# A hybrid attention and gated-linear-attention layer: running sums on VectorE, column groups, tokens transposed by DMA, and another order at a block's end

## The chip, the cores and the metric

The kernel runs on 8 cores of one Trainium2 chip. Each core takes one sequence of the batch, with no traffic between cores, and runs the same program. The time is device microseconds of the slowest core. TensorE is called PE in the views, VectorE DVE, ScalarE ACT, GpSimd POOL and SyncE SP.

## The reference

One layer. The tokens (4096 of width 1024 for each sequence, behind 16 learned meta tokens) go through a layer norm, one input projection to 2320 columns, two groups of heads, an output projection, a layer norm, a SwiGLU feed-forward of inner width 2816, and a last layer norm:

```python
h = layer_norm(jnp.concatenate([meta, x], axis=1), ln_in_g, ln_in_b)
proj = jnp.einsum('bld,de->ble', h, w_in) + b_in
q_s, k_s, v_s, q_g, k_g, v_g, r_g, g_lr = jnp.split(proj, cuts, axis=-1)
o_s = sliding_window_gqa(q_s, k_s, v_s, sinks)            # 8 heads, window 128, meta tokens always seen
gate_logit = jnp.einsum('blr,rk->blk', g_lr, w_gate_lr2) + b_gate_lr2     # rank 16 to 256
log_g = jax.nn.log_sigmoid(gate_logit.astype(jnp.float32)) / GLA_TAU
o_g = chunked_gla(q_g, k_g, v_g, log_g)                   # 4 heads, running sums of log_g within a chunk
o_g = rms_norm(o_g, gla_norm_g) * jax.nn.silu(r_g)
h = layer_norm(ALPHA * h + concat(o_s, o_g) @ w_out, ln1_g, ln1_b)
h = layer_norm(ALPHA * h + swiglu(h), ln2_g, ln2_b)       # meta positions are dropped at the end
```

## The kernel before

The sequence is cut into 8 blocks of 512 tokens, and each block into 4 tiles of 128. One list of steps, `step_order`, is walked by every engine; each engine issues its own share of each step, in that order. A step is a triple of kind, block and index. The list interleaves block b+1's attention with block b's feed-forward:

- front of b+1 (`front_steps`): `k`, `vs`, `q`, `qg`, `kg`, `vg`, `rg` project the block's normed tokens, which lie transposed in HT0. `gl` is the low-rank gate: the 16 gate columns ride in `vs` (weights WVG, 144 wide), ACT copies them to GLT, and `gl` turns them with four float32 matmuls against an identity (L666). `lg` (L677) widens them to 256, ACT takes Exp and Ln (`lg`, `sp`), and `cu` (L689) forms running sums over 128 tokens by eight float32 matmuls with a triangle of -1/16. ACT turns the sums, from PSUM, into the decay factors EB1, EB2 and EBL, by which DVE scales `qg` and `kg`.
- tiles of b+1 (`tile_steps`), filled with `gg`/`gp` half-steps of block b's feed-forward (gate and up, 8 matmuls each, HT1 moving). `sc` scores one of two groups of heads against its own tile (L804), the one before (L806) and the 16 meta keys (L807, 128 stationary columns of which 16 count); `pv` is the weighted sum.
- end of b+1 (`end_steps`): the 22 `dn` steps of block b (8 matmuls each, L849) with, between them, the last tile's `ot` and `op`, the norms `n1`/`m1` of block b+1 and `ln`/`m0` of block b+2, and the turning of the normed tokens: `c0`/`c1` is an ACT copy to bfloat16 into one of two buffers HB (L891), `t0`/`t1` is eight PE transposes of 128x128 into one PSUM bank (L638) and an ACT copy to HT0 or HT1 (L908). The first `gg` of a block waits for `t1` of its tile 3, and the first front step for `t0` of its tile 3.

A norm is a first half on DVE (statistics, L1055 to L1063), one power on POOL (L556), and a last half on DVE (L1073).

Block 0's attention and block 1's start follow a list written by hand, `FIRST`. Weights pass through 5 slots WS of 512 KB (9 until block 2's tokens are loaded). In block 0 POOL's DMAs cast them from float32 and SP writes the bfloat16 copy back to DRAM; from block 1 on SP loads each chunk when the last step that read its slot is done. SP's queue takes its work in the order of the list, so what stands ahead of a load in the list is issued, and waited for, ahead of it. The second half of w_out and two norm tables are loaded by ACT's queue in block 0's `sp` step (L963, L965).

## Time and profile before

| | us |
|---|---|
| median of 3 runs | 1542.56 (1539.03 to 1543.17) |
| the profiled execution, its own time | 1540.13 |
| its span, slowest core | 1538.6 |
| the other cores' spans | 1531.9 to 1538.5 |
| PE busy | 1471.3 (96%) |
| DVE / ACT / POOL busy | 975.0 / 553.7 / 233.1 |
| mean share of the DMA engines | 39.0% in SP's queue, 12.2% in POOL's |

A row of the timeline has the start, the duration from that start to the end of the last of its instructions, the engine, the line, the operands and a count. Matmuls are pipelined, so a duration holds the way through the array once, and the time that a group takes from PE is the distance to the next group's start. Some matmul records are missing (15 for 16, 7 for 8). A float32 matmul leaves two records.

### The profile page before, as it was taken

The numbers are of one execution on the slowest core, as the hardware profiler recorded it, in microseconds if no ns is written. First come the engines' busy times: TensorE is split into PE (matmuls) and PEld (weight loads), VectorE is DVE, ScalarE is ACT, GpSimd is POOL, SyncE is SP. The second block draws the span as 40 slices with busy tenths as digits, with TensorE's granted clock in tenths as the row PEclk, the third lists the DMA queues.
The fourth block names the chain that finished last, engine by engine and source line by source line (L and its number), as shares of the span: only waits on it lengthen the run. The fifth ranks groups of instructions, "written<-read, shape, count | busy, mean of one in ns | idle before, by whom it ended". The sixth has DMA issues, their size and how long they took to land.

```text
span 1538.6 us, 27100 instructions; the slowest of 8 cores (1531.9 to 1538.6 us)
## 1 busy us (share of the span) xinstructions
PE 1471.3 (96%) x8996; PEld 799.8 (52%) x9162; DVE 975.0 (63%) x1736; ACT 553.7 (36%) x1066; POOL 233.1 (15%) x241
## 2 busy tenths in 40 slices
PE   4878999989999999999999999999999999999997
PEld 2545655546554564556545565455655456544443
DVE  6387466665676756667576666667567675762735
ACT  3276433333333523334333333335233343331110
POOL 4021111320111200112011111012011120110201
...
GB/s 179 232 215 60 151 219 216 196 192 218 155 104 123 168 206 107 110 127 182 192 100 109 129 192 179 110 110 164 198 127 108 117 187 138 102 110 143 197 167 110
DMA packets 65571, 236.47 MB, mean 154 GB/s; under 512 B 7294, under 2 KB 7678, under 8 KB 65304
## 3 DMA queue, kind: packets, MB, share of 16 engines
q1 hardware_dynamic: 54204, 193.79, 39.0%
q0 software_dynamic: 10368, 37.79, 12.2%
...
q8 instruction: 78, 1.28, 0.3%
...
## 4 chain that ended last, share of the span: by engine, by line
PE 88%; DMA 4%; issue 3%; DVE 3%; ACT 1%; POOL 1%; ACTq 0%; SPq 0%; DVEq 0%; POOLq 0%
PE PB L608 61%; PE PB L849 16%; DMA wd_s<-WS 2%; PE PB L638 1%; PE PB L804 1%; PE PB L806 1%; PE PB L807 1%; PE PB L689 1%; DMA WS<-w_fd 1%; PE PB L677 1%; DVE LNS L1056 1%; PE PB L820 1%; PE PB L823 0%; DVE TOK L1073 0%; PE PB L779 0%
## 5 line engine op out<-in xcount | busy, mean ns | idle before, releaser
L608 PE MATMUL PB<-HT,WS 128*128 128x512 bf16 x3091 | 714.6, 379 | 10.9 <-DMA WS<-gu_s 2.5
L608 PEld LDWEIGHTS PB<-HT,WS 128*128 128x128 bf16 x3200 | 306.7, 98 | 344.3 <-issue 6.0
L849 PE MATMUL PB<-WS,AT 128*128 128x512 bf16 x1291 | 294.8, 379 | 2.8 <-DMA WS<-w_fd 0.2
L556 POOL TENSOR_TENSOR LNS<-LNS,C 128x1 f32<-128x1 f32 (+1 forms) x97 | 140.5, 1449 | 899.2 <-DVE LNS L1060 899.1
L1044 ACT ACTIVATE SGF<-PB 128x512 f32<-128x512 f32 x176 | 105.0, 597 | 365.0 <-PE PB L608 342.2
L1277 DVE SCALAR_TENSOR_TENSOR SGF<-SGF,PB 128x512 f32<-128x512 f32 x176 | 120.6, 685 | 164.9 <-ACT SGF L1044 163.9
L849 PEld LDWEIGHTS PB<-WS,AT 128*128 128x128 bf16 x1328 | 127.3, 98 | 148.4 <-issue 4.9
L1285 DVE SCALAR_TENSOR_TENSOR AT<-SGF,PB 128x512 bf16<-128x512 f32 x176 | 120.2, 683 | 41.7 <-PE PB L608 38.9
L1073 DVE SCALAR_TENSOR_TENSOR TOK<-TOK,LNS,LNC 128x1024 f32<-128x1024 f32 x95 | 121.7, 1282 | 31.0 <-POOL LNS L556 31.0
L908 ACT ACTIVATE HT<-PB 128x1024 bf16<-128x1024 bf16 x64 | 64.6, 1022 | 178.4 <-PE PB L638 178.4
L1063 DVE SCALAR_TENSOR_TENSOR TOK<-TOK,LNS,LNC 128x1024 f32<-128x1024 f32 x96 | 122.5, 1276 | 0.0
L608 PE MATMUL PB<-W_OUT,OT 128*128 128x512 bf16 x501 | 115.6, 381 | 2.1 <-ACT PT L1033 0.9
L608 PE MATMUL PB<-WS,HT 128*128 128x256 bf16 x896 | 102.8, 275 | 0.0
L1302 DVE SCALAR_TENSOR_TENSOR TOK<-TOK,PB 128x512 f32<-128x512 f32 x60 | 37.2, 682 | 95.8 <-PE PB L849 95.8
L608 PEld LDWEIGHTS PB<-WS,HT 128*128 128x128 bf16 x896 | 88.1, 99 | 15.1 <-issue 0.4
L1272 DVE SCALAR_TENSOR_TENSOR TOK<-TOK,PB 128x512 f32<-128x512 f32 x64 | 43.9, 687 | 73.7 <-PE PB L608 73.4
L608 PEld LDWEIGHTS PB<-W_OUT,OT 128*128 128x128 bf16 x512 | 50.1, 98 | 61.9 <-issue 4.3
L891 ACT ACTIVATE HB<-TOK 128x1024 bf16<-128x1024 f32 x64 | 66.5, 1050 | 35.8 <-DVE TOK L1073 35.8
L1033 ACT ACTIVATE PT<-PB 128x512 bf16<-128x512 f32 x64 | 38.0, 594 | 113.2 <-PE PB L804 109.7
L1055 DVE BATCH_NORM_STATS2 LNS<-TOK 128x6 f32<-128x512 f32 x92 | 63.4, 689 | 5.6 <-DVE TOK L1272 5.2
L1056 DVE BATCH_NORM_STATS2 LNS<-TOK 128x6 f32<-128x512 f32 x96 | 64.9, 676 | 0.4
L638 PE MATMUL PB<-C,HB 128*128 128x128 bf16 x512 | 40.1, 226 | 15.4 <-ACT HB L891 15.4
...
## 6 DMA issues: line engine op xcount, KB each, us to landing
WS<-gu_s SPq DMA_DIRECT2D x154, 512.0 KB, 3.5
WS<-wd_s SPq DMA_DIRECT2D x77, 512.0 KB, 3.3
WS<-wi_s SPq DMA_DIRECT2D x51, 512.0 KB, 4.6
TOK<-x SPq DMA_DIRECT2D x32, 512.0 KB, 8.6
out<-TOK POOLq DMA_DIRECT2D x28, 512.0 KB, 4.4
WS<-w_gu POOLq DMA_DIRECT2D x15, 512.0 KB, 12.9
gu_s<-WS SPq DMA_DIRECT2D x15, 512.0 KB, 12.8
WS<-w_fd POOLq DMA_DIRECT2D x11, 512.0 KB, 11.7
```

The costliest lines, as they stand in the source:

```text
L556: pool.tensor_tensor(out=L[:, 14:15], in0=L[:, 14:15], in1=C32[0:L.shape[0], C_NH:C_NH + 1], op=ALU.pow).then_inc(g_rs, 1)
L608: ins = pe.matmul(o, lhsT=l, rhs=r, start=(idx == 0), stop=(idx == n - 1))
L849: ins = pe.matmul(PB[own + j][:, :], lhsT=AT[:, fc, j * 128:(j + 1) * 128], rhs=W[:, w0:w0 + 512], start=(fc == 0), stop=(fc == NFC - 1))
L891: act.activation(out=HB[n % 2][:], in_=TOK[tok(b, i)][:], func=AF.Copy).then_inc(a_hb, 1)
L908: act.activation(out=dst[:, :, i * 128:(i + 1) * 128], in_=PH[bk[0]].rearrange("p (k t) -> p k t", k=8), func=AF.Copy).then_inc(a_ht, 1)
L1044: act.activation(out=SGF[i % 2][:], in_=PB[4 if i % 2 == 0 else 6][:, :], func=AF.Tanh, scale=0.5).then_inc(a_sg, 1)
L1055: dve.bn_stats(out=L[:, 0:6], in_=t[:, 0:512])
L1056: dve.bn_stats(out=L[:, 6:12], in_=t[:, 512:1024]).then_inc(d_ls, 1)
L1063: dve.scalar_tensor_tensor(out=t, in0=t, scalar=L[:, 12:13], in1=LNC[0:P, gain, :], op0=ALU.subtract, op1=ALU.mult).then_inc(d_lt, 1)
L1073: dve.scalar_tensor_tensor(out=t, in0=t, scalar=L[:, 14:15], in1=LNC[0:P, gain + 1, :], op0=ALU.mult, op1=ALU.add).then_inc(d_lo, 1)
L1277: dve.scalar_tensor_tensor(out=SGF[i % 2][:], in0=SGF[i % 2][:], scalar=1.0, in1=PB[4 + 2 * (i % 2)][:, :], op0=ALU.add, op1=ALU.mult).the ...
L1285: dve.scalar_tensor_tensor(out=AT[:, i, :], in0=SGF[i % 2][:], scalar=0.5, in1=PB[5 + 2 * (i % 2)][:, :], op0=ALU.mult, op1=ALU.mult).then ...
```

## The change

- **Tokens turned by DMA.** From block 1 on for `t1`, and from block 2 on for `t0`, the eight PE transposes, their PSUM bank and the ACT copy are replaced by one DMA transpose from HB to HT0 or HT1, issued by SP, which waits for the ACT copy to HB. Those are 28 + 24 = 52 of 64 steps. The ACT copy into a buffer HB then waits for the DMA that read it two copies earlier.
- **New end of a block.** `end_steps` puts all norms, copies and turns behind `dn` 13; the last eight `dn` steps follow with nothing between.
- **Scans.** `cu` has no matmul; eight scans on DVE (`tensor_tensor_scan`, 128 tokens each, in place in GE) form the sums, and ACT reads them from SBUF with scale -1/16.
- **Low-rank gate in column groups.** `vs` is 128 wide and shares k's weight chunk; `gl` is eight matmuls with 32 stationary columns and 512 moving ones, four of them in the four groups of 32 output partitions, twice. `lg` gives the gate with features on partitions, one float32 matmul of 512 columns for two of 256, and its weights sum the four groups.
- **Meta scores in column groups.** Both groups of heads are scored against the meta keys in the even `sc` step: two matmuls with 32 stationary columns in place of two with 128.
- **Loads moved.** The second half of w_out and two tables are issued by SP, behind three of block 1's token loads; `FIRST` has another order; the scratch of the squares has a buffer of its own, and OSB has four parts for two.

```diff
-    s = [(("k", b, 0), 1.8), (("vs", b, 0), 2.0), (("q", b, 0), 1.8), (("gl", b, 0), 0.5), (("q", b, 1), 1.8)]
+    s = [(("k", b, 0), 1.8), (("vs", b, 0), 2.0), (("gl", b, 0), 1.8), (("q", b, 0), 1.8), (("q", b, 1), 1.8)]
     s += [(("lg", b, 0), 1.0), (("lg", b, 1), 1.0), (("sp", b, 0), 0.0), (("q", b, 2), 1.8), (("q", b, 3), 1.8)]
-    s += [(("cu", b, 0), 1.0), (("cu", b, 1), 1.0)]
+    s += [(("cu", b, 0), 0.0), (("cu", b, 1), 0.0)]
...
-    s = [("c1", b, 0), ("c1", b, 1)] + d[0] + [("ot", b, 3), ("m1", b, 2)] + d[1] + [("op", b, 3), ("n1", b, 3)] + d[2]
-    s += d[3] + [("t1", b, 0)] + d[4] + [("m1", b, 3), ("c1", b, 2)] + d[5] + [("t1", b, 1)] + n0("ln", 0) + d[6] + d[7]
-    s += [("c1", b, 3), ("t1", b, 2)] + n0("m0", 0) + d[8] + n0("c0", 0) + d[9] + d[10] + [("t1", b, 3)] + n0("t0", 0) + d[11] + n0("ln", 1)
-    s += d[12] + n0("m0", 1) + d[13] + n0("c0", 1) + n0("ln", 2) + d[14] + d[15] + n0("t0", 1)
-    s += n0("m0", 2) + n0("ln", 3) + d[16] + n0("c0", 2) + d[17] + n0("m0", 3) + d[18] + n0("t0", 2)
-    s += d[19] + n0("c0", 3) + d[20] + d[21] + n0("t0", 3)
+    s = [("c1", b, 0), ("t1", b, 0), ("c1", b, 1), ("t1", b, 1)] + d[0] + [("ot", b, 3), ("m1", b, 2)] + d[1] + [("op", b, 3), ("n1", b, 3)]
+    s += d[2] + [("c1", b, 2), ("t1", b, 2)] + d[3] + n0("ln", 0) + d[4] + [("m1", b, 3)] + d[5] + [("c1", b, 3), ("t1", b, 3)] + n0("m0", 0)
+    s += d[6] + n0("ln", 1) + d[7] + n0("c0", 0) + n0("t0", 0) + d[8] + n0("m0", 1) + d[9] + n0("c0", 1) + n0("t0", 1) + d[10]
+    s += n0("ln", 2) + d[11] + n0("ln", 3) + d[12] + n0("m0", 2) + n0("c0", 2) + n0("t0", 2) + d[13] + n0("m0", 3) + n0("c0", 3) + n0("t0", 3)
+    for n in range(14, 22):
+        s += d[n]
...
-        ln00 c000 t000 m000 ln01 ln02 m001 c001 c002 c003 xl10 ln03 m002 m003 t001 xl11 t002 t003 ml00 lo00 km00 vs00 gl00
...
+        xl10 c000 ln00 t000 ln01 c001 t001 m000 m001 c002 xl11 ln02 c003 ln03 xl12 t002 t003 m002 m003 ml00 lo00 km00 gl00
...
+def by_dma(kind, b):
+
+    return b >= (2 if kind[1] == "0" else 1)
...
+        if kind in ("t0", "t1") and by_dma(kind, b):
+            k = 0
...
+        ONES = C32[:, C_MSK:C_MSK + 1].broadcast_to([128, 128])
+        GC = [GE[:, 2 * i:2 * i + 2, :].rearrange("p a b -> p (a b)").rearrange("p (j t) -> p j t", j=4) for i in range(2)]
...
+        def turned(on, n):
+
+            if n >= 12:
+                on.wait_ge(m_ht[n % 2], 16 * ((n - 12) // 2 + 1))
+            else:
+                on.wait_ge(a_ht, n + 1)
...
+                elif kind == "sp" and b == 0:
+                    on.wait_ge(a_ln, 4)
+                    for m in range(4):
+                        sp.dma_start(out=WOF[m][:], in_=w_out[1, :, m * 1024:(m + 1) * 1024]).then_inc(m_wof, 16)
+                    for m in range(2, 4):
+                        sp.dma_start(out=LNC[:, m, :], in_=lnv[m].partition_broadcast(128)).then_inc(m_lnc, 16)
...
+                elif kind in ("t0", "t1") and by_dma(kind, b):
+                    n = htn[("c" + kind[1], b, i)]
+                    dst = HT0 if kind == "t0" else HT1
+                    on.wait_ge(a_hb, n + 1)
+                    turn_to_free(on, kind, b)
+                    sp.dma_start_transpose(out=dst[:, :, i * 128:(i + 1) * 128], in_=HB[n % 2][:]).then_inc(m_ht[n % 2], 16)
...
-                elif kind == "gl":
-                    on.wait_ge(m_c32, 16)
-                    on.wait_ge(a_glt, 2 * b + 2)
+                    on.wait_ge(g_set, 5)
                     o = bank(bk[0], a_glr, b + 1)
-                    for j in range(4):
-                        ins = pe.matmul(o[:, j * 128:(j + 1) * 128], lhsT=GLT[:, j * 16:j * 16 + 128], rhs=IDF, start=True, stop=True)
+                    for r in range(2):
+                        for g in range(4):
+                            kk = 4 * r + g
+                            ins = pe.matmul(o[32 * g:32 * g + 32, :], lhsT=WGL[:, kk * 16:kk * 16 + 32], rhs=HT0[:, kk, :], start=(r == 0),
+                                            stop=(r == 1))
...
                 elif kind == "lg":
-                    on.wait_ge(m_wg2, 16)
+                    on.wait_ge(m_tab, 32)
                     on.wait_ge(a_glr, b + 1)
                     on.wait_ge(d_set, 3)
                     o = bank(bk[0], a_ge, 2 * b + i + 1)
-                    for m in range(2):
-                        ins = pe.matmul(o[:, m * 256:(m + 1) * 256], lhsT=GLR[:, (2 * i + m) * 128:(2 * i + m + 1) * 128],
-                                        rhs=WG2[:, :], start=True, stop=True)
...
-                elif kind == "cu":
+                elif kind == "cu" and b == 0 and i == 1:
                     on.wait_ge(m_c32, 16)
-                    on.wait_ge(a_sp, b + 1)
-                    o = bank(bk[0], a_cu, 2 * b + i + 1)
-                    for j in range(4):
-                        ins = pe.matmul(o[:, j * 128:(j + 1) * 128], lhsT=GE[:, j, i * 128:(i + 1) * 128], rhs=TRI,
-                                        start=True, stop=True)
-                    ins.then_inc(p_cu, 1)
-                    if b == 0 and i == 1:
-                        on.wait_ge(a_meta, A_META["sp"])
-                        o = bank(bk[1], a_meta, A_META["cu"])
...
                     on.wait_ge(a_meta, A_META["km"])
                     own = bank(bk[0], a_pt, n0 + 1)
                     prev = bank(bk[1], a_pt, n0 + 2) if t > 0 else None
-                    met = bank(bk[2], a_ptm, n + 1)
                     pe.matmul(own[:, :], lhsT=KST[:, k, 128 + 128 * j:256 + 128 * j], rhs=qv, start=True, stop=True).then_inc(p_sc, 1)
                     if t > 0:
                         pe.matmul(prev[:, :], lhsT=KST[:, k, 128 * j:128 + 128 * j], rhs=qv, start=True, stop=True).then_inc(p_sc, 1)
-                    pe.matmul(met[:, :], lhsT=KMF[:, 32 * t + 16 * k:32 * t + 16 * k + 128], rhs=qv, start=True, stop=True).then_inc(p_sc, 1)
+                    if k == 0:
+                        met = bank(bk[2], a_ptm, n + 2)
+                        for h in range(2):
+                            ins = pe.matmul(met[32 * h:32 * h + 32, :], lhsT=KMF[:, 32 * t + 16 * h:32 * t + 16 * h + 32],
+                                            rhs=QST[:, 4 * h:4 * h + 4, j * 128:(j + 1) * 128], start=True, stop=True)
+                        ins.then_inc(p_sc, 1)
...
                     on.wait_ge(d_set, 3)
-                    act.activation(out=GLR[0:16, :], in_=PB[bk[0]][0:16, :], func=AF.Identity, bias=bias(C_GLR, slice(0, 16)),
-                                   scale=1.0).then_inc(a_glr, 1)
+                    act.activation(out=GLR[:, :], in_=PB[bk[0]][:, :], func=AF.Identity, bias=bias(C_GLR),
+                                   scale=bias(C_GLS)).then_inc(a_glr, 1)
...
                 elif kind == "cu":
-                    on.wait_ge(p_cu, 2 * b + i + 1)
+                    on.wait_ge(d_cs, 2 * b + i + 1)
                     on.wait_ge(a_cu, 2 * b)
                     on.wait_ge(d_og, 4 * b)
                     if b > 0:
                         on.wait_ge(d_sbf, 4 * b + 1)
-                    src = PB[bk[0]]
-                    act.activation(out=EBL[:, b % 2, i, :], in_=src[:].rearrange("p (j c) -> p j c", j=4)[:, :, 127], func=AF.Exp)
-                    act.activation(out=EB1[:, i, :], in_=src[:, :], func=AF.Exp, bias=LN8, scale=1.0)
-                    act.activation(out=EB2[:, i, :], in_=src[:, :], func=AF.Exp, scale=-1.0).then_inc(a_cu, 1)
+                    src = GE[:, 2 * i:2 * i + 2, :]
+                    act.activation(out=EBL[:, b % 2, i, :], in_=GC[i][:, :, 127], func=AF.Exp, scale=-1.0 / 16.0)
+                    act.activation(out=EB1[:, i, :], in_=src, func=AF.Exp, bias=LN8, scale=-1.0 / 16.0)
+                    act.activation(out=EB2[:, i, :], in_=src, func=AF.Exp, scale=1.0 / 16.0).then_inc(a_cu, 1)
                     if b == 0 and i == 1:
                         on.wait_ge(p_meta, P_META["cu"])
...
+                    if k == 0:
+                        on.wait_ge(p_sc, ns + (3 if t > 0 else 2))
+                        on.wait_ge(d_set, NDSET)
+                        for h in range(2):
+                            on.wait_ge(p_pv, n - 1 + h)
...
+                elif kind == "cu":
+                    on.wait_ge(m_c32, 16)
+                    on.wait_ge(a_sp, b + 1)
+                    for j in range(4):
+                        ins = dve.tensor_tensor_scan(out=GC[i][:, j, :], data0=ONES, data1=GC[i][:, j, :], initial=0.0, op0=ALU.mult, op1=ALU.add)
+                    ins.then_inc(d_cs, 1)
                 elif kind == "qg":
                     on.wait_ge(p_qg, 2 * b + i + 1)
```

How the instructions stand, PE at the end of a steady block, before: `dn` is PB<-WS,AT, `op` is PB<-W_OUT,OT, and the transposes are PB<-C,HB.

```order
L849 MATMUL PB<-WS,AT 128x512 x16
L638 MATMUL PB<-C,HB 128x128 x8
L849 MATMUL PB<-WS,AT 128x512 x16
L638 MATMUL PB<-C,HB 128x128 x8
L849 MATMUL PB<-WS,AT 128x512 x24
L638 MATMUL PB<-C,HB 128x128 x16
L849 MATMUL PB<-WS,AT 128x512 x40
L638 MATMUL PB<-C,HB 128x128 x8
L849 MATMUL PB<-WS,AT 128x512 x24
L638 MATMUL PB<-C,HB 128x128 x8
L849 MATMUL PB<-WS,AT 128x512 x24
L638 MATMUL PB<-C,HB 128x128 x8
L608 MATMUL PB<-HT,WS 128x512 x32
```

The same place with the change:

```order
L814 MATMUL PB<-C,OGB 128x128 x4
L887 MATMUL PB<-WS,AT 128x512 x8
L646 MATMUL PB<-W_OUT,OT 128x512 x16
L887 MATMUL PB<-WS,AT 128x512 x160
L646 MATMUL PB<-HT,WS 128x512 x32
L646 MATMUL PB<-WS,HT 128x128 x32
```

The 64 transposes between `dn` steps are gone, and 20 `dn` steps stand in one piece ahead of the next block's work.

PE in the front, before: two feed-forward halves and `k`, then `vs` (128x144), `gl` (float32, 128x128, x4), `lg`, `cu` (PB<-C,GE).

```order
L608 MATMUL PB<-HT,WS 128x512 x32
L608 MATMUL PB<-WVG,HT 128x144 x32
L608 MATMUL PB<-HT,WS 128x512 x8
L666 MATMUL PB<-C,OGB 128x128 x4
L608 MATMUL PB<-HT,WS 128x512 x16
L677 MATMUL PB<-WG,GLR 128x256 x4
L608 MATMUL PB<-HT,WS 128x512 x24
L689 MATMUL PB<-C,GE 128x128 x8
L608 MATMUL PB<-HT,WS 128x512 x40
L608 MATMUL PB<-WS,HT 128x256 x32
L608 MATMUL PB<-HT,WS 128x512 x8
L608 MATMUL PB<-WS,HT 128x256 x64
```

With the change:

```order
L646 MATMUL PB<-HT,WS 128x512 x32
L646 MATMUL PB<-WS,HT 128x128 x32
L707 MATMUL PB<-HT,WGL 32x512 x8
L646 MATMUL PB<-HT,WS 128x512 x24
L718 MATMUL PB<-GLR,WG 128x512 x2
L646 MATMUL PB<-HT,WS 128x512 x64
L646 MATMUL PB<-WS,HT 128x256 x32
L646 MATMUL PB<-HT,WS 128x512 x8
L646 MATMUL PB<-WS,HT 128x256 x64
L646 MATMUL PB<-HT,WS 128x512 x8
```

`gl` (32x512 x8) stands ahead of `q`, and `cu`'s eight matmuls are gone.

SP's queue over the end of a steady block, before, with what each row waits for (p_gu and p_dn are done feed-forward steps, so freed slots):

```order
L455 DMA WS<-gu_s 128x2048 [waits p_gu] x13
L455 DMA WS<-wd_s 128x2048 [waits p_gu] x5
L455 DMA WS<-wd_s 128x2048 [waits p_dn] x6
L455 DMA WS<-gu_s 128x2048 [waits p_dn]
L455 DMA WS<-wi_s 128x1024 [waits p_dn]
L455 DMA WS<-gu_s 128x2048 [waits p_dn]
L455 DMA WS<-wi_s 128x2048 [waits p_dn] x2
```

With the change, from the third transpose of `t1` on:

```order
L535 DMA_TRANSPOSE HT<-HB 128x8x128 [waits a_hb]
L484 DMA WS<-wd_s 128x2048 [waits p_dn] x2
L535 DMA_TRANSPOSE HT<-HB 128x8x128 [waits a_hb]
L484 DMA WS<-wd_s 128x2048 [waits p_dn]
L535 DMA_TRANSPOSE HT<-HB 128x8x128 [waits a_hb,p_k,p_gl]
L484 DMA WS<-wd_s 128x2048 [waits p_dn]
L535 DMA_TRANSPOSE HT<-HB 128x8x128 [waits a_hb]
L484 DMA WS<-wd_s 128x2048 [waits p_dn]
L535 DMA_TRANSPOSE HT<-HB 128x8x128 [waits a_hb]
L484 DMA WS<-gu_s 128x2048 [waits p_dn]
L535 DMA_TRANSPOSE HT<-HB 128x8x128 [waits a_hb]
L484 DMA WS<-wi_s 128x2048 [waits p_dn]
```

Each transpose waits for ACT's copy (a_hb), and the weight loads behind it in this queue wait with it.

## Rows read from the trace of the kernel before

**Rows 1.** The page, busy time of an engine and its share of the span.

```profile
PE 1471.3 (96%) x8996; PEld 799.8 (52%) x9162; DVE 975.0 (63%) x1736; ACT 553.7 (36%) x1066; POOL 233.1 (15%) x241
```

**Rows 2.** Waits of PE: waiter, releaser, total us, times, longest.

```profile
PE PB L638 <- ACT HB L891: 15.4, 5, 6.1
PE PB L696 <- ACT HT L967: 5.2, 1, 5.2
...
PE PB L608 <- DMA WS<-gu_s: 2.5, 1, 2.5
PE PB L608 <- DMA WS<-wi_s: 2.5, 2, 2.0
```

**Rows 3.** Timeline of PE, end of a steady block.

```profile
652.17 3.62 PE L849 MATMUL PB<-WS,AT 128*128 128x512 bf16 x15
655.62 0.61 PE L638 MATMUL PB<-C,HB 128*128 128x128 bf16 x8
656.07 3.62 PE L849 MATMUL PB<-WS,AT 128*128 128x512 bf16 x16
```

**Rows 4.** Timeline of PE, front of the next block.

```profile
697.18 2.16 PE L608 MATMUL PB<-WVG,HT 128*128 128x144 bf16 x32
699.40 1.67 PE L608 MATMUL PB<-HT,WS 128*128 128x512 bf16 x7
700.91 1.05 PE L666 MATMUL PB<-C,OGB 128*128 128x128 f32 x8
701.80 3.62 PE L608 MATMUL PB<-HT,WS 128*128 128x512 bf16 x16
...
712.16 1.95 PE L689 MATMUL PB<-C,GE 128*128 128x128 f32 x16
713.94 8.80 PE L608 MATMUL PB<-HT,WS 128*128 128x512 bf16 x39
```

**Rows 5.** Timeline of PE around the only column-group matmuls, block 0's meta state.

```profile
76.25 0.27 PE L608 MATMUL PB<-AT,HT 128*128 128x256 bf16 x1
76.45 0.24 PE L739 MATMUL PB<-HT 16*64 16x128 bf16 x2
```

```profile
76.53 0.22 PE L739 MATMUL PB<-HT 16*64 16x128 bf16 x2
76.68 0.29 PE L746 MATMUL PB<-C,KTT 128*128 128x128 bf16 x2
```

**Rows 6.** Timeline of DVE, the same end: a norm's two halves, and four residual additions.

```profile
653.30 0.69 DVE L1055 BATCH_NORM_STATS2 LNS<-TOK 128x6 f32<-128x512 f32 x1 [0.17 <-DVE TOK L1272]
...
655.07 1.28 DVE L1063 SCALAR_TENSOR_TENSOR TOK<-TOK,LNS,LNC 128x1024 f32<-128x1024 f32 x1
656.94 1.29 DVE L1073 SCALAR_TENSOR_TENSOR TOK<-TOK,LNS,LNC 128x1024 f32<-128x1024 f32 x1 [0.59 <-POOL LNS L556]
...
668.03 2.48 DVE L1302 SCALAR_TENSOR_TENSOR TOK<-TOK,PB 128x512 f32<-128x512 f32 x4 [4.98 <-PE PB L849]
```

**Rows 7.** Timeline of ACT and its queue in block 0's gate chain.

```profile
44.25 5.87 ACTq L963 DMA_DIRECT2D TOK<-w_out  x1
...
54.86 0.41 ACT L967 ACTIVATE HT<-HT 16x256 f32<-16x256 f32 x1 [9.39 <-issue]
```

**Rows 8.** Windows: length, busy of PE, PEld, DVE, ACT, POOL; PEclk, DMA share, GB/s.

```profile
155.00:295.00 140.00, 139.01 (x852) 74.83 (x868) 85.11 (x158) 52.25 (x110) 27.02 (x39) 1.00 0.93 193
295.00:322.00 27.00, 26.65 (x156) 13.27 (x156) 15.90 (x25) 9.01 (x9) 6.02 (x6) 1.00 0.91 201
...
644.00:692.00 48.00, 47.65 (x271) 23.72 (x275) 29.67 (x46) 16.23 (x17) 7.29 (x5) 1.00 0.37 121
```

**Rows 9.** DMA: a queue's packets, MB and share; issues with KB and us to landing.

```profile
q1 hardware_dynamic: 54204, 193.79, 39.0%
...
WS<-w_fd POOLq DMA_DIRECT2D x11, 512.0 KB, 11.7
...
WS<-wi_s SPq DMA_DIRECT2D x6, 256.0 KB, 2.6
```

**Rows 10.** The page's costly groups: DVE's plain 512-column float32 operation, mean in ns.

```profile
L1277 DVE SCALAR_TENSOR_TENSOR SGF<-SGF,PB 128x512 f32<-128x512 f32 x176 | 120.6, 685 | 164.9 <-ACT SGF L1044 163.9
```

More of the change, by code:

```diff
@@ L453, in load_weights @@
                 src = {"wi": wi_s, "gu": gu_s, "wd": wd_s}[c.name][c.i]
-                n = 1024 if (c.name, c.i) == ("wi", 0) else 2048
-                sp.dma_start(out=WSV[c.slot][:, 0:n], in_=src[:, 0:n]).then_inc(m_ws[c.slot], 16)
+                sp.dma_start(out=WSV[c.slot], in_=src).then_inc(m_ws[c.slot], 16)
             def keep_weights(key):
@@ L622, in _ @@
                 if kind in ("k", "vs", "q", "qg", "kg", "vg", "rg", "gl"):
-                    on.wait_ge(a_ht, htn[("c0", b, 3)] + 1)
+                    for j in range(2, 4) if b > 1 else (3,):
+                        turned(on, htn[("c0", b, j)])
                 if kind == "lo":
-                    on.wait_ge(m_c16, 16)
+                    on.wait_ge(m_c16, 32)
                     on.wait_ge(a_meta, A_META["hb"])
@@ L643, in _ @@
                     o = bank(bk[0], a_k, 2 * b + 2)
-                    mm_group(o[:, :], [(W[:, kk * 128:kk * 128 + 128], HT0[:, kk, :]) for kk in range(8)]).then_inc(p_k, 1)
+                    mm_group(o[:, :], [(W[:, kk * 256:kk * 256 + 128], HT0[:, kk, :]) for kk in range(8)]).then_inc(p_k, 1)
                 elif kind == "km":
@@ L658, in _ @@
-                    if b == 0:
-                        o = bank(bk[2], d_meta, D_META["vs"])
-                        mm_group(o[0:16, 0:128], [(HMT[:, kk, :], WVG[:, kk, 0:128]) for kk in range(8)]).then_inc(p_meta, 1)
-                elif kind == "gl":
-                    on.wait_ge(m_c32, 16)
-                    on.wait_ge(a_glt, 2 * b + 2)
-                    o = bank(bk[0], a_glr, b + 1)
-                    for j in range(4):
-                        ins = pe.matmul(o[:, j * 128:(j + 1) * 128], lhsT=GLT[:, j * 16:j * 16 + 128], rhs=IDF, start=True, stop=True)
+                    W = weights(step)
@@ L675, in _ @@
                     o = bank(bk[0], a_ge, 2 * b + i + 1)
-                    for m in range(2):
-                        ins = pe.matmul(o[:, m * 256:(m + 1) * 256], lhsT=GLR[:, (2 * i + m) * 128:(2 * i + m + 1) * 128],
-                                        rhs=WG2[:, :], start=True, stop=True)
-                    ins.then_inc(p_lg, 1)
+                    pe.matmul(o[:, :], lhsT=WG2[:, i * 128:(i + 1) * 128], rhs=GLR[:, :], start=True, stop=True).then_inc(p_lg, 1)
                     if b == 0 and i == 1:
@@ L827, in _ @@
                     W = weights(step)
-                    on.wait_ge(a_ht, htn[("c1", b, 3)] + 1)
+                    for j in range(2, 4) if b > 0 else (3,):
+                        turned(on, htn[("c1", b, j)])
                     o = bank(4 + 2 * (i % 2), d_sg, n + 1)
@@ L891, in _ @@
                     act.activation(out=HB[n % 2][:], in_=TOK[tok(b, i)][:], func=AF.Copy).then_inc(a_hb, 1)
-                elif kind in ("t0", "t1"):
+                elif kind in ("t0", "t1") and not by_dma(kind, b):
                     n = htn[("c" + kind[1], b, i)]
@@ L961, in _ @@
                     if b == 0:
-                        for m in range(4):
-                            act.dma_start(out=WOF[m][:], in_=w_out[1, :, m * 1024:(m + 1) * 1024]).then_inc(m_wof, 16)
-                        for m in range(2, 4):
-                            act.dma_start(out=LNC[:, m, :], in_=lnv[m].partition_broadcast(128)).then_inc(m_lnc, 16)
                         on.wait_ge(a_meta, A_META["lg"])
@@ L1336, in lay_out @@
     wg2 = np.zeros((128, 256), np.float32)
-    wg2[0:16] = f("w_gate_lr2")[0]
+    for g in range(4):
+        wg2[32 * g:32 * g + 16] = f("w_gate_lr2")[0]
+        c32[32 * g:32 * g + 16, C_GLS] = 1.0
     wg2[16] = f("b_gate_lr2")[0]
```

214 lines of the change are left out of this document (105 added, 109 removed).

## The prediction

> **What bounds the kernel now.** The page's busy times come first: PE is busy for 1471.3 us, 96% of the span, DVE for 63%, ACT for 36% [rows 1]. So the time is the sum of what stands in PE's queue, plus the few places where PE waits. The waits of PE say where these are [rows 2]: for ACT's copy ahead of a transpose (15.4 us in five waits, at the start of the program), for ACT in block 0's gate chain (5.2 us), and for weights (2.5 and 2.5 us, at the end of block 0's feed-forward). In a steady block PE waits for nobody. A microsecond taken from PE's queue there is therefore a microsecond of the span, as long as nothing else gets late. The timeline of PE gives prices, read as the distance between the starts of two groups [rows 3, 4]. Two more views bound what can get late: DVE's work at the end of a block [rows 6] and the DMA engines' share [rows 8, 9].
>
> A unit first: 16 matmuls of 512 columns take from 652.17 to 655.62, 3.45 us, so 0.216 us each, 0.42 ns a column [rows 3]. A `dn` step or a feed-forward half-step of eight is 1.73 us.
>
> **Tokens turned by DMA.** A `t` step's eight transposes stand from 655.62 to 656.07: 0.45 us of PE [rows 3]. The lower end is that; the upper is the group's own duration, 0.61, which counts the way through the array. The next group starts at 0.45, so I take that. 52 steps go: 23.4 us (upper end 31.7). ACT loses 52 copies, which costs or gives nothing while PE leads.
>
> **Scans.** `cu` stood from 712.16 to 713.94, 1.78 us in each of 8 blocks [rows 4]: 14.2 us. DVE gets 8 scans a block. No scan is in the trace; one of 128 elements lies between a quarter of a plain 512-column operation, 0.17 us, and the whole of it, 0.685 [rows 10], so 1.4 to 5.5 us a block. They follow `sp` on ACT, and the norms and feed-forward products queued behind them on DVE wait with them; PE has `q` 2 and 3 (3.46 us) between the gate and its users, and DVE has 37% idle [rows 1]. I take nothing; if the cover fails it is at most 5.5 - 3.46, or 2 us a block.
>
> **Narrower `vs`.** 144 columns took 699.40 - 697.18 = 2.22 us [rows 4]. 16 columns fewer in 32 matmuls are 32 x 16 x 0.42 ns = 0.21 us, over 8 blocks 1.7 us.
>
> **Low-rank gate.** It stood from 700.91 to 701.80, 0.89 us [rows 4]. Eight matmuls of 512 columns are 2 x 0.216 = 0.43 us if four column groups run together, and 8 x 0.216 = 1.73 us if they do not. The trace has one place with column groups, two 64 wide [rows 5]: two matmuls start at 76.45 and two at 76.53. One after another, 128 columns each, the last would start 3 x 0.054 = 0.16 us after the first, and it starts at 0.08. So groups run together. But the place costs something at both ends: the matmul ahead has 256 columns from 76.25, done at 76.36, and the first in a group starts 0.09 us later; the last pair is done at 76.58 and the next whole matmul starts at 76.68, 0.10 later. I take 0.19 us for a visit. The gate is then 0.62 us and saves 0.27, over 8 blocks 2.2 us (3.7 with no price for the visit, a loss of 8.2 if nothing overlaps).
>
> **Meta scores.** For each of 32 tiles two matmuls, 0.43 us, become one pair, 0.216 + 0.19 = 0.41: 0.8 us in all, between a gain of 6.9 (32 x 0.216, no price for a visit) and a loss of 6.1 (32 x 0.19, no overlap).
>
> The Trainium skill's page "TensorEngine Tiling (Array Packing)", under Key Properties, says that tiles of one mode run in parallel and that a change of mode drains the engine. By its first half alone the two column-group edits would give 10.6 us in place of my 3.0; the drain speaks against the meta scores, which go in and out of the mode 32 times, and the trace agrees with it by the 0.09 and 0.10 us above.
>
> **Gate columns `lg`.** The same 1024 float32 columns in two matmuls for four: nothing. With all `q` and `k` work as before, PE's queue is shorter by 23.4 + 14.2 + 1.7 + 2.2 + 0.8 = 42.3 us.
>
> **The start.** ACT stood 9.39 us in its own queue issuing the w_out loads (the first took 5.87 us), and PE waited 5.2 us for the copy behind it [rows 2, 7]. SP now issues them: 5.2 us less. The ends are a gain of 9.4 and a loss of about as much, since those loads are now queued behind block 1's tokens and ACT needs them in the `rg` step; the rewritten `FIRST` moves much else, which I leave at nothing.
>
> **Block 0's end.** From 155 to 322 us the DMA engines are 93% and 91% busy with casts and write-backs, and behind it PE already waits for weights [rows 2, 8]. What PE saves there is not cashed: eight `t` steps, 3.6 us. And eight transposes join a full queue: 9% of some 44 us is 4 us of room. With 0.8 to 2 us of all engines for each (below) that is 2 to 12 us more. I take 8 in all.
>
> **The end of a steady block.** Here the last transpose must land before the front starts. Times are those of the block before [rows 3, 6]. `dn` 2 starts at 652.17, so `dn` 10 is done at 667.7, `dn` 21 at 686.7, and two half-steps later, at 690.2, `k` needs HT0. DVE starts at 653.3. A first half is 3.05 us (653.30 to 656.35), a last half 1.29. Three of each end at 666.3, the four residual additions of `dn` 10 (2.48) at 670.3, two more of each at 679.0, and ACT's copy a good microsecond later, 680.2. That leaves 10.0 us for the transpose. The nearest rows are a 256 KB load in SP's queue, 2.6 us to landing, and a casting DMA of POOL, 11.7 [rows 9]; same queue and same bytes speak for the first, so it is hidden. SP itself is held until 680.2, and behind the transpose stands the load of the slot freed by `dn` 13 at 672.9; its chunk is needed at 690.2, so it is late by 7 us and still in time.
>
> **Sum.** 42.3 + 5.2 - 8 = 39.5 us. From the profiled execution's 1540.1 us that gives 1500.6; the median of the runs stands 2.4 above that execution, so I name 1502.
>
> **Rivals.**
> - The transposes fill the DMA engines: slower. By bytes one costs 39.0% of 1538.6 us over 193.79 MB, times 0.26 MB: 0.81 us of all engines. By packets, if it is cut in 1024 rows of 256 bytes, each as dear as a mean packet (0.39 x 1538.6 x 16 / 54204 = 0.177 us), it costs 64 x 0.177 = 11.3 us [rows 9]. At the end of a steady block 63% of 44 us, less what PE no longer spends, is some 27 us free [rows 8], and four loaded slots of 3.45 us less one load's landing lend about 10 more: 37 / 8 = 4.6 us each. Above that every block pays eight times the excess. At 4.8 us the gain is gone; at 5.5 us it is 6 x 8 x 0.9 = 43 us, and block 0's end about 36, together 1580. Against it: the bytes are few, and I know no row of such a packet. Chance 0.13. "Advanced Engine Details and Errata" of the Trainium skill, X-Bar Transpose, says that such DMAs are as fast as plain ones, which would be the 0.81; no run so far shows it.
> - The wait of the last transpose is the new bound: a landing above 10.0 us, or a c-copy held by HB's reader, stalls PE in each of six blocks. With 11.7 us to landing and DVE some 1.3 late it is 3 us a block, 18 us: 1519. For it: DVE has no pause left in this stretch. Chance 0.15.
> - Column groups do not overlap with 32 columns: 8.2 + 6.1 lost in place of 3.0 won, 17.3 us: 1518. The one place with groups speaks against it, with other widths [rows 5]. Chance 0.10.
> - Better: no price for a visit (7.6) and nothing lost at block 0's end (8): 1485. Chance 0.12.
>
> **How the numbers follow.** The forecast, 1491 to 1511, gets 0.50. The range runs from 1484 to 1545: it takes in the better case, both middle rivals and the mild half of the slow one, and leaves out its worse half and a start that gains more than I see. A measurement of this kernel tells some 0.3% (4.6 us) from no change. Faster by more: 0.84, the four cases without a full DMA queue (0.87) less 0.03 for a mishap in each block that eats them; within: 0.05, that and the mild edge of the slow case; slower: 0.11, the rest of it.
>
> **What would show it.** In the profile after: PE busy near 1430 us, with no new releaser above a few us in its waits; `gl` and the meta pairs with starts a few ns apart and gaps near 0.1 us on both sides; the scans below 0.7 us; the transposes landing in less than 10 us, with the DMA share at the end of a steady block near 0.5; and PE's wait for weights after block 0 grown from 5 to about 13 us. Wrong would be: DMA share at 0.9 in steady blocks, PE waiting for HT0 or for weights in each, or gate matmuls 0.2 us apart.

## The result and the profile after

The changed kernel takes 1527.45 us, the median of 4 runs; the kernel before took 1541.53 beside it. The ratio is 0.9907, with an interval of 0.9893 to 0.992. Forecast were 1502 us, a gain of 39.5; the gain is 14. In some executions the cores of one or both dies show a lower granted clock and take longer (one of these four, 1553.33 us): the medians in this document count every execution, the ratios only the others. The profiled execution took 1525.12 us, its slowest core's span is 1523.6.

The page's busy times, to be held against [rows 1]:

```profile
PE 1445.8 (95%) x8586; PEld 740.0 (49%) x8586; DVE 991.6 (65%) x1799; ACT 509.7 (33%) x998; POOL 230.3 (15%) x242
```

PE's busy time fell by 25.5 us, but it now waits more. PE's waits and the two that stand behind them (waiter, releaser, total us, times, longest), to be held against [rows 2]:

```profile
ACT HB L932 <- DMA HT<-HB: 44.1, 8, 16.4
POOL WS L571 <- DMA wd_s<-WS: 35.1, 6, 16.0
PE PB L887 <- DMA WS<-w_fd: 16.7, 3, 9.2
PE PB L677 <- ACT HB L932: 11.6, 4, 4.7
PE PB L646 <- DVE QTZ L1187: 8.5, 6, 1.7
...
PE PB L646 <- DMA WS<-gu_s: 3.8, 1, 3.8
```

Two waits are new: 16.7 us for the float32 weights of the down projection (w_fd), all at block 0's end, and 8.5 us for DVE's scaled queries QTZ, about 1.4 us in each of six fronts. Block 0's end in the windows (columns as in [rows 8], clock, DMA share and GB/s last):

```profile
266.00:300.00 34.00, 23.99 (x102) 10.07 (x101) 18.75 (x29) 3.10 (x3) 4.85 (x6) 0.85 1.18 143
...
300.00:350.00 50.00, 38.78 (x181) 17.73 (x180) 19.55 (x32) 10.18 (x15) 6.25 (x9) 0.86 0.83 207
646.00:690.00 44.00, 43.68 (x208) 19.61 (x207) 28.72 (x45) 7.82 (x8) 7.28 (x5) 1.00 0.85 179
```

The DMA engines move less (143 GB/s; before, 193 to 201 in [rows 8]) at a share of 1.18. A share above 1 says that the records of packets overlap, so it measures time that packets spend in an engine, and I read it as holding their waiting too. PE idles, and its granted clock falls to a mean of 0.85 of the full 2.4 GHz: a second, smaller loss in the same stretch. SP's and PE's timelines there:

```profile
261.95 8.84 SPq L535 DMA_TRANSPOSE HT<-HB  x2
270.88 1.26 SPq L491 DMA_DIRECT2D wd_s<-WS  x2
...
286.24 13.74 SPq L535 DMA_TRANSPOSE HT<-HB  x1
300.08 0.52 SPq L491 DMA_DIRECT2D wd_s<-WS  x1
```

```profile
292.92 5.64 PE L887 MATMUL PB<-WS,AT 128*128 128x512 bf16 x16 [9.22 <-DMA WS<-w_fd]
...
313.10 12.70 PE L887 MATMUL PB<-WS,AT 128*128 128x512 bf16 x48 [6.68 <-DMA WS<-w_fd]
```

The issue of one transpose alone holds SP's queue for 13.74 us, and the write-back behind it, on which POOL's next cast waits, for as long. Behind each wait PE runs slowly at first: 16 matmuls take 5.64 us where [rows 3] has 3.62, and 48 take 12.70 for some 10.5. From 313.10 to 317.00 us the granted clock is 0.50, the lower level of 1.2 GHz, after a wait of 6.7 us, and from 318 on it is 1.00 again.

One step is a good ruler for where time went: `op` (PB<-W_OUT,OT), which stands once in each of a block's four tiles. Block 1's last and block 2's first, before and then after:

```profile
280.13 3.62 PE L608 MATMUL PB<-W_OUT,OT 128*128 128x512 bf16 x16
...
406.17 3.62 PE L608 MATMUL PB<-W_OUT,OT 128*128 128x512 bf16 x16
```

```profile
266.26 3.62 PE L646 MATMUL PB<-W_OUT,OT 128*128 128x512 bf16 x16
...
411.42 3.62 PE L646 MATMUL PB<-W_OUT,OT 128*128 128x512 bf16 x16
```

From one to the other it is 145.16 us, before 126.04; up to block 1's last the changed kernel is 13.9 us ahead. These two are meant by "`op` to `op`" below.

A steady block, whose end answers to [rows 3] and front to [rows 4]. In the kernel before, the first step behind `dn` 21 stood here:

```profile
690.27 7.07 PE L608 MATMUL PB<-HT,WS 128*128 128x512 bf16 x32
```

The changed kernel's rows, then its meta scores:

```profile
653.57 35.01 PE L887 MATMUL PB<-WS,AT 128*128 128x512 bf16 x160
688.42 7.07 PE L646 MATMUL PB<-HT,WS 128*128 128x512 bf16 x32
695.32 1.95 PE L646 MATMUL PB<-WS,HT 128*128 128x128 bf16 x32
697.20 0.61 PE L707 MATMUL PB<-HT,WGL 128*32 128x512 bf16 x8
697.75 5.35 PE L646 MATMUL PB<-HT,WS 128*128 128x512 bf16 x24
...
704.66 13.98 PE L646 MATMUL PB<-HT,WS 128*128 128x512 bf16 x64
719.93 0.27 PE L646 MATMUL PB<-WS,HT 128*128 128x256 bf16 x1 [1.29 <-DVE QTZ L1187]
```

```profile
737.57 0.38 PE L838 MATMUL PB<-QST,KST 128*128 128x512 bf16 x1
737.87 0.39 PE L842 MATMUL PB<-QST,KMT 128*32 128x512 bf16 x2
738.20 2.98 PE L646 MATMUL PB<-HT,WS 128*128 128x512 bf16 x13
```

Twenty `dn` steps run without a gap and the transposes are hidden. The column groups run together: `gl` takes 0.55 us. A meta pair starts 0.30 after the matmul ahead of it, and the matmul behind it 0.33 after the pair; between plain 512-column matmuls each of the two distances is 0.216. And DVE's timeline ahead of the wait:

```profile
709.91 0.69 DVE L1075 BATCH_NORM_STATS2 LNS<-TOK 128x6 f32<-128x512 f32 x1
...
713.55 1.28 DVE L1093 SCALAR_TENSOR_TENSOR TOK<-TOK,LNS,LNC 128x1024 f32<-128x1024 f32 x1 [0.59 <-POOL LNS L594]
714.75 0.68 DVE L1301 SCALAR_TENSOR_TENSOR SGF<-SGF,PB 128x512 f32<-128x512 f32 x1
715.35 2.63 DVE L1179 TENSOR_TENSOR_SCAN GE<-C,GE 128x128 f32<-128x128 f32 x8
718.26 3.06 DVE L1187 SCALAR_TENSOR_TENSOR QTZ<-PB,C,G 64x512 bf16<-64x512 f32 x4 [0.29 <-ACT G L995]
```

A norm of the block before, then the scans, then QTZ, with nearly no idle time.

### The profile page after: what moved, and what is told of

It is laid out like the page before. It is cut to its first block, busy times and chain, and to the rows that moved or that the text cites. A ratio compares the mean times of both kernels' runs of the same rounds, so it can differ in the third digit from the quotient of the medians.

```text
span 1523.6 us, 26039 instructions; the slowest of 8 cores (1516.9 to 1523.6 us)
## 1 busy us (share of the span) xinstructions
PE 1445.8 (95%) x8586; PEld 740.0 (49%) x8586; DVE 991.6 (65%) x1799; ACT 509.7 (33%) x998; POOL 230.3 (15%) x242
## 4 chain that ended last, share of the span: by engine, by line
PE 75%; DVE 10%; issue 5%; DMA 5%; POOL 3%; ACT 2%; DVEq 1%; SPq 0%; POOLq 0%; ACTq 0%
PE PB L646 52%; PE PB L887 16%; POOL LNS L594 2%; DMA HT<-HB 2%; DMA wd_s<-WS 2%; DVE LNS L1076 1%; DVE LNS L1075 1%; DVE TOK L1093 1%; DVE AT L1309 1%; PE PB L836 1%; DVE SGF L1301 1%; PE PB L838 1%; PE PB L842 1%; DVE GE L1179 1%; DVE LNS L1078 1%
## 5 line engine op out<-in xcount | busy, mean ns | idle before, releaser
L646 PE MATMUL PB<-HT,WS 128*128 128x512 bf16 x3216 | 732.5, 380 | 4.7 <-DMA WS<-gu_s 3.8
L887 PE MATMUL PB<-WS,AT 128*128 128x512 bf16 x1328 | 297.9, 383 | 19.1 <-DMA WS<-w_fd 16.7
L646 PE MATMUL PB<-WS,HT 128*128 128x256 bf16 (+1 forms) x1152 | 119.1, 264 | 8.5 <-DVE QTZ L1187 8.5
L646 PEld LDWEIGHTS PB<-WS,HT 128*128 128x128 bf16 x1152 | 104.4, 100 | 27.7 <-issue 13.1
L1011 ACT ACTIVATE QST<-PB,C 64x512 bf16<-64x512 f32 x64 | 43.6, 682 | 25.6 <-PE PB L646 24.6
L1043 ACT ACTIVATE OT<-PB 128x1024 bf16<-128x1024 bf16 x32 | 32.7, 1022 | 40.6 <-PE PB L814 40.5
```

Source lines behind the costliest of these rows:

```text
L646: ins = pe.matmul(o, lhsT=l, rhs=r, start=(idx == 0), stop=(idx == n - 1))
L887: ins = pe.matmul(PB[own + j][:, :], lhsT=AT[:, fc, j * 128:(j + 1) * 128], rhs=W[:, w0:w0 + 512], start=(fc == 0), stop=(fc == NFC - 1))
```

## Experiments

Theory: block 0's end is lost because its eight transposes stand in DMA engines that casts and write-backs already fill; the wait for QTZ comes from the scans in a DVE queue full of norms. Rivals: the new order of steps, SP's queue by its order, or ACT.

**t_late.** The first of seven block ends as before: PE turns those eight tokens, in the old order.

```diff
-    return b >= (2 if kind[1] == "0" else 1)
+    return b >= (3 if kind[1] == "0" else 2)
...
+    if b == 1:
+        return end_before(b, nblk, dn)
```

> The changed kernel, with the first of the seven block ends (t1 of block 1, t0 of block 2, beside block 0's down projections) left as it was: PE transposes and the old order there, DMA transposes from the next end on. Theory A (the eight DMA transposes in block 0's end meet a full DMA queue, and the casts and write-backs that PE's weights depend on stand behind them): PE's wait for w_fd, 16.7 us in the changed kernel, falls below 3 us and the time is about 1510 us, 17 below the changed kernel. Theory B (PE arrives at block 0's end 14 us earlier than before and the casts cannot be quicker, whoever transposes): the waits stay above 10 us and the time is 1520 or more.

Measured: 1506.31 us, ratio 0.9774 (0.9757 to 0.9792). No wait for w_fd above 0.5 us is left, and `op` to `op` is 125.90 us for 145.16. So the loss lies in what this one end changed, transposes and order together, and it is 21 us.

**t_pe.** PE turns all tokens, old order at every end; the rest of the change stays (`by_dma` returns False).

> The changed kernel with all transposes on PE and the old order of a block's end everywhere; scans, column groups and the new list for block 0 stay. Against the run with only the first end left as before, each of six ends should cost 3.3 us more, what PE saved between two op steps in the steady trace (38.1 to 34.85 us): about 1530 us under theory A, with block 0's end no slower than in the kernel before. If DMA transposes cost something in steady blocks too (slower loads, SP held), the difference is under 12 us.

Measured: 1522.91 us (0.9885, 0.9869 to 0.99). Against t_late, the six steady ends, turned by DMA and in the new order, are worth 16.6 us, 2.8 each. The wait for QTZ is still there (8.2 us), so it does not come from the transposes.

**t_act.** The transposes are issued by ACT's queue (`act.dma_start_transpose`), and SP's is free of them.

> The changed kernel with all DMA transposes issued by ACT's queue in place of SP's, so SP's write-backs and loads no longer wait for ACT's copies or for the issue of a transpose. If SP's order is what delays the write-backs in block 0's end: most of 17 us come back, about 1512 us. If the DMA engines are simply full there (share 1.18 in the window): within 4 us of the changed kernel, 1524 to 1531, with ACT held in its queue in SP's place.

Measured: 1541.64 us (1.0009, 0.9996 to 1.0022). PE's waits, and the DMA view's queue that now holds only transposes:

```profile
PE PB L640 <- ACT OT L1043: 17.2, 7, 10.7
PE PB L881 <- DMA WS<-w_fd: 15.2, 3, 11.5
```

```profile
q10 hardware_dynamic: 54912, 13.64, 7.1%
```

That is slower than either expectation had it, by 14 us than the changed kernel. The wait for w_fd stays, so SP's order alone does not make it; ACT is held on top. No cast of POOL waits for a write-back of wd_s any more (35.1 us in the changed kernel), but the w_fd casts land after up to 25.4 us. The queue's row gives a transpose a price of its own: 0.071 x 1537.6 / 52 = 2.1 us of all engines, a mean that takes in the eight in the full stretch, with 54912 / 52 = 1056 packets for 0.262 MB, so some 1024 of 256 bytes.

**order8** and **four** part order and number. order8 is the changed kernel with the old order at block 0's end; four is order8 with `return b >= 2`, so that only the four `t0` of block 2 are transposes.

```diff
+    if b == 1:
+        return end_before(b, nblk, dn)
```

> The changed kernel with one edit: block 1's end (and with it block 2's first tokens) keeps the order of the kernel before, while its eight tokens' turns are still DMA transposes in SP's queue, as in the changed kernel. It parts the two things that t_late took back together. Theory (the eight transposes in full DMA engines are the loss; each measured 2.1 us of all engines in t_act): PE still waits some 12 to 17 us for w_fd's casts and gu_s at block 0's end, and the time is 1520 to 1530 us, near the changed kernel's 1527. Rival (the order of the steps there is the loss): the waits shrink to a few us and the time is near t_late's 1506.

> As order8, but the four tokens of t1 in block 1 are turned by PE again, and only the four of t0 in block 2 by DMA. Theory (each transpose takes 2.1 us of all DMA engines, and the loss goes by their number): about half of the distance between t_late (1506, none) and the kernel with eight, so 1512 to 1519 us, with about half of the waits for w_fd. Rival (the casts are held by single transposes that stand in front of one certain load, not by the sum): the time is at one of the two ends, under 1510 or over 1522, according to which four hurt.

Measured: order8 1544.42 us (1.0001, 0.9975 to 1.0027), four 1530.86 (0.9931, 0.9911 to 0.995). The executions behind order8's ratio lie in two groups, at 1533.7 to 1537.2 and 1543.8 to 1544.5; its trace is of the first. Neither run came out as the theory had it. order8 and t_late differ in the eight transposes alone, so these cost 27 to 38 us in the old order. The new order is not the loss; against order8 it is worth some 13 us (6 to 17 by the two groups). And half the transposes do not cost half: 24.6 us. Timelines of PE, and of SP in four:

```profile
339.53 6.15 PE L663 MATMUL PB<-HT,WS 128*128 128x512 bf16 x16 [19.82 <-DMA HT<-HB]
```

```profile
286.03 2.96 SPq L552 DMA_TRANSPOSE HT<-HB  x1
289.10 2.63 SPq L508 DMA_DIRECT2D wd_s<-WS  x1
311.12 0.32 SPq L501 DMA_DIRECT2D WS<-gu_s  x1
...
317.32 1.24 SPq L552 DMA_TRANSPOSE HT<-HB  x1
```

The first transpose landed after 22.7 us. Then the load of gu_s waited for a write-back until 311.12, and the next transpose stood behind it until 317.32, though ACT's copy for it was done at 296. So in this order SP's queue does take part. With two buffers HB the four follow one another, and `k` waits 19.8 us; in order8 it waits 19.8 us too. In the old order the last turn stands at the last `dn`, with no room for that. Whether more buffers HB would help was not run.

**half_wb** and **no_wb** take load off that stretch in the changed kernel. half_wb writes half of each w_fd chunk back, and later loads read that half twice. no_wb leaves these write-backs out, and later loads read the gate's chunks in their place, so POOL's casts wait for PE alone. In both the down projection lacks its right weights from block 1 on. hold2_no_wb is the control: the same edit on hold2 (below), in which PE turns this end's tokens. The main lines of no_wb's edit:

```diff
-                elif kind in ("gg", "dn") and b == 0 and begun[chunk_of(step)] == step:
+                elif kind == "gg" and b == 0 and begun[chunk_of(step)] == step:
...
-                src = {"wi": wi_s, "gu": gu_s, "wd": wd_s}[c.name][c.i]
+                src = {"wi": wi_s, "gu": gu_s, "wd": gu_s}[c.name][c.i]
```

> The changed kernel, all of its transposes and its order kept, with one edit: of each of the eleven w_fd chunks only the first half is written back to DRAM in block 0 (2.9 MB less), and each later load of such a chunk reads that half twice, so the second halves of the down projection's weights are wrong from block 1 on. The loads keep their bytes. Theory (block 0's end is late because the DMA engines are full there): by the bytes of SP's queue before, 0.81 us for 0.26 MB, it takes some 9 us of all engines out of the window from 240 to 335 us, about half of what the eight transposes put in; PE's wait for w_fd falls from 16.7 us to under 10 and the time from 1527 to 1512 to 1519. Rival (the transposes and write-backs wait for each other in SP's queue, whatever their bytes): the wait stays over 13 us and the time over 1523.

> The changed kernel, its transposes and its order kept, with no write-back of the w_fd chunks in block 0; later loads of the down projection's weights read the gate projection's chunks in their place (as many bytes), so that product is wrong from block 1 on. POOL's casts then wait only for PE to leave a slot. Theory (the route of the loss is the write-back: transposes delay it, 35.1 us of POOL's waits are for it, and the casts behind it come late): PE's wait for w_fd falls from 16.7 us to under 3, and the time is 1505 to 1513 us. Rival (the transposes slow the casts themselves in the DMA engines, or hold ACT's copies and DVE): the wait for w_fd stays over 8 us, or one for HT0 takes its place, and the time stays over 1517.

> The same edit on hold2, where block 0's end is turned by PE: the control. The write-backs cost PE hardly anything there (1.5 us for gu_s and 2.4 for wi_s), so the time should be 1493 to 1497 us. If the write-back is the whole route of the transposes' loss, no_wb stands above it by the fixed front's 9.3 us (1506.3 - 1497.0) and by little else; if not, by 18 us or more.

Measured: half_wb 1526.63 us (0.9902, 0.9873 to 0.993), no_wb 1518.1 (0.9856, 0.9838 to 0.9873), hold2_no_wb 1491.62 (0.9688, 0.9671 to 0.9706). Half the bytes gave nothing: the wait for w_fd is 19.9 us, and the share is 1.10 and 0.89 in the same two windows, for 1.18 and 0.83. So it was not the bytes of the write-backs; the packets of the stretch (255 to 345 us) are nearly as many, 11908 for 12119.

Without the write-backs 9.4 us come back (1527.45 to 1518.1), of which the control has 5.4. The gap between no_wb and its control is 26.5 us; 9.3 of it is the front (hold2, below), and 17.2 remain. So the write-back is not the only route. In the changed kernel it is one: the casts land no later than in hold2, but they are issued later, the last at 315.1 us for 293.9, because POOL waits for the write-backs. Tile WS, issues of the casts and time to landing (least, median, most; one cast of w_gu is counted with them), of the changed kernel and of hold2:

```profile
L571 POOL DMA_DIRECT2D WS<-w_fd x11: 527/572/612, 242.7 to 315.1; - x11
...
DMA to landing us min/median/max: 5.4/10.8/16.5
```

```profile
L589 POOL DMA_DIRECT2D WS<-w_fd x11: 527/538/612, 243.5 to 293.9; - x11
...
DMA to landing us min/median/max: 7.6/11.3/14.6
```

The same of no_wb and of the control, both without write-backs:

```profile
L572 POOL DMA_DIRECT2D WS<-w_fd x11: 527/572/612, 243.2 to 293.5; - x11
...
DMA to landing us min/median/max: 5.9/12.5/23.4
```

```profile
L590 POOL DMA_DIRECT2D WS<-w_fd x11: 527/535/612, 243.8 to 292.5; - x11
...
DMA to landing us min/median/max: 6.8/8.5/11.3
```

and their windows:

```profile
266.00:300.00 34.00, 25.56 (x108) 10.88 (x109) 23.78 (x36) 2.44 (x3) 10.52 (x11) 0.86 1.18 114
```

```profile
266.00:300.00 34.00, 34.00 (x195) 16.86 (x193) 21.20 (x32) 11.95 (x12) 9.05 (x10) 1.00 0.78 135
```

Here SP and POOL issue nothing but transposes and casts between 266 and 300 us, and that is enough for PE to wait. The casts are issued at the same times as in the control, but the slowest lands after 23.4 us for 11.3; the transposes' landing is 11.4 us in the median and 33.2 at most, for 3.8 and 6.2 in t_late's steady ends. So the two kinds of DMA slow each other. That this happens in the engines, and not on the way to them, is my reading of the share of 1.18; no run parts the two.

**norms** is the changed kernel with the last norm of the block before (`n2` and `m2` of tile 3) held back until the scans are issued; **hold2** is t_late with the same norm held, until behind `kg` 1. hold2's edit:

```diff
-            order += norms[:1]
-            norms = norms[1:]
+            if len(norms) > 2 or ("kg", b + 1, 1) in order:
+                order += norms[:1]
+                norms = norms[1:]
```

**scan1** is t_late with two of eight scans in each block (`for j in range(1)`); the other six sums are left out, so the gate's decay is another.

> The changed kernel with the last two of the previous block's norm halves (n2 and m2 of tile 3) moved behind the scans in the front, so that the scans stand some 5 us earlier in DVE's queue. If PE's 8.5 us of waits for QTZ come from the scans' place behind the norms: they fall under 2 us and the time is about 1520 us. If they come from the scans' own 2.6 us a block, they stay at 5 us or more and the time is 1525 or more.

> t_late with one more edit: the last norm of the previous block (n2 and m2 of its tile 3, 4.8 us of DVE from 690.47 to 695.31 in t_late's trace) stands behind kg 1 in the front, not ahead of the scans; unlike in norms, nothing of it comes between the scans and the products for qg and kg. Theory (PE's 1.3 us wait for QTZ in every block is DVE's full queue ahead of the scans): the scans start some 3 us earlier, near 692.5 on the scale of t_late's 695.90, PE's wait for QTZ falls from 8.4 us to under 2, the period of a block by about 1.3 us, and the time from 1506 to 1497 to 1500. Rival (DVE is late by the sum of its work, wherever it stands): the wait only moves, to VG, G or to a tile's product, and the time stays within 3 us of 1506.

> t_late with six of the eight scans of each block left out (one of the four token tiles in each half of the features is summed, the other three keep the gate's logarithms unsummed, so the gate's decay is another there). Theory (the scans' own time, 0.33 us each, in a full DVE queue is what PE waits for): DVE has 2.0 us less ahead of QTZ, PE's wait for QTZ of 8.4 us goes, and the time is 1498 us, give or take 2. Rival (ACT's decay factors or its table loads behind the scans set QTZ's start): the wait stays above 5 us and the time within 3 us of 1506.

Measured: norms 1531.33 us (0.994, 0.9922 to 0.9958), with 9.0 us of wait for QTZ in twelve pieces: the norm had come between scans and QTZ instead. Another 4.8 us are lost at block 0's end (`op` to `op` 149.93 us), which was not followed up. hold2 1497.02 (0.9717, 0.97 to 0.9734), scan1 1500.73 (0.9742, 0.9727 to 0.9758, wait for QTZ 2.2 us). DVE's timeline in hold2:

```profile
690.29 2.62 DVE L1197 TENSOR_TENSOR_SCAN GE<-C,GE 128x128 f32<-128x128 f32 x8
693.21 3.06 DVE L1205 SCALAR_TENSOR_TENSOR QTZ<-PB,C,G 64x512 bf16<-64x512 f32 x4 [0.29 <-ACT G L1013]
```

The wait for QTZ is gone, and 9.3 us with it. Either cure helps: less scan time gives 5.6 us, less queued ahead 9.3. What failed in norms was the place. hold2 is 30 us faster than the changed kernel and 43.2 (1540.22 beside it) faster than the one before, with all scans in place.

**wof_act** is hold2 with w_out's second half and two tables loaded by ACT's queue again (`act.dma_start` in `sp`).

> hold2 with one edit: the second half of w_out and two norm tables are loaded by ACT's queue in block 0's sp step again, as before the change. Theory of the prediction's term for the start (5.2 us come from there): ACT's queue holds its copy for the gate chain by some 9 us again, PE waits for it some 5 us, op of block 0's first tile starts 4 to 6 us later than in hold2, and the time is 1500 to 1503 us. Rival (the new order of the start gives what was won there, and covers ACT's issue): op starts within 2 us of hold2's, and the time within 3 us of 1497.

Measured: 1508.33 us (0.9783, 0.9755 to 0.9812), 11.3 above hold2 where 3 to 6 were expected; `op` of block 0's first tile starts at 112.18 for 100.16. ACT's own timeline and PE's:

```profile
43.90 6.59 ACTq L998 DMA_DIRECT2D TOK<-w_out  x1
...
55.43 0.41 ACT L1002 ACTIVATE HT<-HT 16x256 f32<-16x256 f32 x1 [9.57 <-issue]
```

```profile
57.98 3.57 PE L658 MATMUL PB<-HT,WS 128*128 128x512 bf16 x8 [8.50 <-DVE KTT L1212]
```

In the new order the decay factors stand behind that issue as well, and PE waits 8.5 us.

## Why the prediction was wrong

The sign was right and the size was not. By the same stretches, spans against spans:

| stretch | forecast | measured |
|---|---|---|
| up to block 1's last `op` | +9.9 | +13.9 |
| from there to block 2's first | -2.0 | -19.1 |
| the rest | +31.6 | +20.2 |
| sum | +39.5 | +15.0 |

(The forecast's 42.3 is shared out by the steps in each stretch.) PE's busy time is 1445.8 us, where about 1430 was named. In the rest, a steady block takes 177.56 us (last `op` to last `op`) for 181.42, so it gains 3.9 where 6.0 were forecast; the wait for QTZ is 1.4 of the difference and the block's end 0.35.

- **Block 0's end: the step that failed.** The prediction took 8 us for it, in "with 0.8 to 2 us of all engines for each ... that is 2 to 12 us more". With that term the stretch was to lose 2.0 us; it lost 19.1. Without it the stretch was to gain 6.0, so the term came out at 25 us, 1.3 of them the wait for QTZ in block 2's front. t_late gives 21 back. The place and the cause were named; the price was not. A transpose takes 2.1 us of all engines in t_act, just past the end of the bounds, and the prediction's own sum with it is 8 x 2.1 - 4 + 3.6 = 16 us: it took a low value out of its bounds. But adding up engine time was also the wrong way to price it. Four transposes cost more than half of what eight do, and no_wb's slowest cast lands 12 us late with no write-back of w_fd left. What counted were single landings, up to 19.9 us in the changed kernel, and issues of up to 13.74. They held ACT's copies for 44.1 us through two buffers, and by SP's queue the write-backs on which POOL's casts waited 35.1 us. On PE's side the stretch has 21.2 us of waits for weights where the kernel before has 5.2. PE's lower clock came on top and was in no step: by the rows of the four groups behind the waits about 7 us, an estimate (5.64 for 3.62, 12.70 for 10.5, 3.57 for 1.89, 3.10 for 1.95).
- **Scans: "I take nothing; if the cover fails it is ... 2 us a block".** The cover failed. A scan takes 0.33 us, inside the bounds, but DVE's 37% idle is an average: ahead of QTZ it has none. There are 8.5 us of waits, and hold2 brings 9.3 back. The 3.46 us of `q` counted as cover were already spent by the norm queued ahead.
- **The start** was forecast at 5.2 from rows of the old order and is better by 4.0 than forecast; wof_act shows the loads to be worth 11.3 in the new one.
- **Tokens turned by DMA, steady ends.** From `dn` 2 to the first step behind `dn` 21 there were 38.10 us and are now 34.85: 3.25 saved for 3.6 forecast. They are hidden, as said. Landing is 3.8 us in the median in t_late, where all 44 stand in steady ends, far below the 10.0 of slack. The share of the stretch is 0.85, not the 0.5 forecast, and 0.72 in t_late (627 to 671 us) at the same 179 GB/s. Less the 0.37 x 48 us of before, that is 1.7 to 2.5 us of all engines for each of eight, an estimate, against a break-even of 4.6. "Advanced Engine Details and Errata" of the Trainium skill, X-Bar Transpose, has such DMAs as fast as plain ones; here one takes 2.1 us of all engines, the mean of t_act, where 0.81 is a plain one's price by bytes, and the measurement decides.
- **Column groups** came out right. `gl` saves 0.34 us (0.27 forecast), a meta pair with its way in and out costs 0.30 + 0.33 - 0.216 = 0.41, as forecast. "TensorEngine Tiling (Array Packing)" of the Trainium skill, Key Properties, has tiles in parallel and a drain at a mode change; the rows agree, with eight matmuls in 0.55 us and 0.30 and 0.33 in place of 0.216 around a pair.
- **Narrower `vs`** saves 0.34 for 0.21.

None of the rivals was what happened. The first had a mechanism near to it, full DMA engines, but in steady blocks; there the price stayed below its threshold.
